# A static order of work made from 23 newly estimated stage durations

**Trace summary.** The page is one execution under the profiler, slowest core; times in us unless marked ns, Lnnn a source line. Parts: engine busy times, 40 slices in busy tenths (PEclk is TensorE's granted clock), DMA queues, the critical chain, the costliest instruction groups (busy, mean ns, idle before and its releaser), DMA issues. The chain is left out here.

```text
span 1294.2 us, 26861 instructions
## 1 busy us (share of the span) xinstructions
PE 1181.3 (91%) x11789; PEld 1103.0 (85%) x11789; DVE 576.7 (45%) x1048; ACT 387.1 (30%) x531; POOL 11.9 (1%) x29
## 2 busy tenths in 40 slices
PE   5679879989977779999999999969999999989997
PEld 3478868878866659999999998959999999989996
DVE  1355966567777563433333335462222222353322
ACT  1343482372221005722222221142222322331121
POOL 0000110000000000000000000000000000000000
PEclk9779989989996659999999999979999999989998
DMA  9802643123260016525333221312332332223201
GB/s 304 255 3 91 137 153 100 55 86 114 80 162 7 2 35 66 150 66 153 90 90 90 89 82 33 98 33 68 95 97 68 94 97 60 74 78 90 72 20 70
DMA packets 191033, 116.76 MB, mean 90 GB/s; under 512 B 36650, under 2 KB 189351, under 8 KB 190678
## 3 DMA queue, kind: packets, MB, share of 16 engines
q1 hardware_dynamic: 190358, 115.16, 32.0%
q0 software_dynamic: 576, 0.14, 0.1%
HBM read 108.31 MB, written 6.96 MB: 89 GB/s over the span
## 5 line engine op out<-in xcount | busy, mean ns | idle before, releaser
L813 PE MATMUL ps<-high_parts,scr_parts 128*128 128x272 f32 x2976 | 577.0, 293 | 16.8 <-DVE hT_parts L2703 8.2
L813 PEld LDWEIGHTS ps<-high_parts,scr_parts 128*128 128x128 f32 x2976 | 474.2, 190 | 22.3 <-issue 8.7
L813 PE MATMUL ps<-hT_parts,scr_parts 128*128 128x272 f32 x1552 | 431.9, 290 | 0.0
L2600 DVE TENSOR_TENSOR scr_parts<-ring,scr_parts 128x1024 fp32r<-128x1024 f32 (+1 forms) x108 | 138.6, 1284 | 338.6 <-ACT scr_parts L1780 335.7
L1780 ACT ACTIVATE scr_parts<-ring 128x1024 fp32r<-128x1024 f32 (+1 forms) x108 | 119.6, 1108 | 566.2 <-PE ps L813 539.9
L813 PEld LDWEIGHTS ps<-hT_parts,scr_parts 128*128 128x128 f32 x1552 | 288.9, 190 | 0.0
L813 PE MATMUL ps<-pj_parts,scr_parts 128*128 128x272 f32 x992 | 168.8, 295 | 5.7 <-DVEq L1910 5.7
L813 PEld LDWEIGHTS ps<-pj_parts,scr_parts 128*128 128x128 f32 x992 | 142.8, 191 | 7.3 <-DVEq L1910 6.4
L813 PE MATMUL ps<-high_parts,pj_parts 128*128 128x272 f32 x352 | 110.7, 315 | 24.9 <-ACT rstd L1651 7.9
L813 PE MATMUL ps<-high_parts,ring_parts 128*128 128x272 f32 x352 | 105.1, 299 | 0.0
L813 PE MATMUL ps<-hT_parts,pj_parts 128*128 128x272 f32 x352 | 105.0, 298 | 0.0
(11 more groups left out here) (323 smaller groups left out, 1079.4 us busy)
## 6 DMA issues: line engine op xcount, KB each, us to landing
ring<-in_w_in_dram SPq DMA_DIRECT2D x62, 512.0 KB, 5.4
ring<-in_ada_w_dram SPq DMA_DIRECT2D x48, 512.0 KB, 5.1
ring<-in_ffn_w_in_dram SPq DMA_DIRECT2D x44, 512.0 KB, 5.0
ring<-in_ffn_w_out_dram SPq DMA_DIRECT2D x16, 384.0 KB, 3.6
ring<-in_ffn_w_out_dram SPq DMA_DIRECT2D x16, 320.0 KB, 4.1
ring<-in_w_out_dram SPq DMA_DIRECT2D x8, 512.0 KB, 4.0
x_scratch<-scr SPq DMA_DIRECT2D x1, 2176.0 KB, 13.1
scr<-x_scratch SPq DMA_DIRECT2D x1, 2176.0 KB, 11.4
```

Of the source, the lines that this page charges most:

```text
L813: return pe.matmul(out, lhsT, rhs, start=start, stop=stop, skip_group_check=True)
L2600: dve.tensor_tensor(lo, src, hi.bitcast(F32), SUB).then_inc(w_split, 1)
```

**Starting point.**

| | before |
|---|---|
| time, median of 3 (lowest to highest) | 1295.23 us (1294.41 to 1298.27) |
| the profiled execution's own time | 1295.95 us |
| its span | 1294.2 us |
| PE busy | 1181.3 us (91%) |
| DVE busy | 576.7 us (45%) |
| ACT busy | 387.1 us (30%) |
| mean granted TensorE clock | 0.937 |

**Reference program.**

```python
def _trunk(x, c, states, P, final_norm_w):
    ...
    hmix = (_rms(x, p['norm1_w']) * (1 + sc1) + sh1).astype(x.dtype)
    y, st = _mixer(hmix, tuple(s[l].astype(jnp.float32) for s in states), p)
    x = x + gt1 * y
    hffn = (_rms(x, p['norm2_w']) * (1 + sc2) + sh2).astype(x.dtype)
    x = x + gt2 * _swiglu(hffn, p['ffn_w_in'], p['ffn_w_out'])
    ...

def _mixer(h, st, p):
    proj = (h @ p['w_in']).astype(jnp.float32)
    ...
    o, S_gdn = _gated_delta(q, k, v, beta, logd, S_gdn)
    ...
    o, S_hg = _hgrn2(jax.nn.silu(...), kg, h_i..., logf, S_hg)
    ...
    y, S_ssd = _ssd_scan(Ch, Bh, xh * dt[..., None], dt * -jnp.exp(p['ssd_a_log']), S_ssd)
    ...
    hh, C_ml, n_ml, m_ml = _mlstm(qm, km, vm, ig, lf, C_ml, n_ml, m_ml)
    ...
    up = jnp.einsum('btnw,nwd->btnd', branches, p['w_branch'].astype(jnp.float32))
    merged = jnp.einsum('btnd,btnd->btd', gates, up)
    y = merged.astype(h.dtype) @ p['w_out']
    return y, (S_gdn, buf_gdn, S_hg, S_ssd, buf_ssd, C_ml, n_ml, m_ml)
```

**Modification.** 23 numbers of `COSTS` get other values. They are used nowhere but in `shared_order`; no instruction is added, removed or altered, and only the order in which each engine meets the stages can differ. Keys are prefixes of stage names; stages of the sample tile with an entry in `SAMPLE_COSTS` are as before.

```diff
-COSTS = {..., "g_lower": 3.0, ..., "g_uc": 0.5, ..., "h_sc": 1.1,
-         "h_add": 1.8, ...
-         "h_g": 3.0, ... "g_y": 1.7, ...
-         "g_tokens": 1.2, "g_rows": 1.6, "g_bcast": 1.0, "g_kk": 0.9, "g_first": 0.8, "g_x": 1.0,
-         "g_sk": 1.2, "g_out": 0.8,
-         "h_kd": 2.0, "h_tok": 1.4, "h_out0": 1.8,
-         "s_bcast": 1.0, "s_out0": 1.1,
-         "m_tok": 1.5, "m_bcast": 0.6, "m_out0": 1.6,
-         "m_denc": 3.1, ...}
+COSTS = {..., "g_lower": 3.6, ..., "g_uc": 0.6, ..., "h_sc": 1.0,
+         "h_add": 1.6, ...
+         "h_g": 2.7, ... "g_y": 1.6, ...
+         "g_tokens": 1.5, "g_rows": 2.2, "g_bcast": 1.6, "g_kk": 1.6, "g_first": 1.2, "g_x": 1.2,
+         "g_sk": 1.8, "g_out": 1.2,
+         "h_kd": 2.6, "h_tok": 1.7, "h_out0": 1.6,
+         "s_bcast": 1.6, "s_out0": 1.3,
+         "m_tok": 1.9, "m_bcast": 1.2, "m_out0": 1.4,
+         "m_denc": 3.4, ...}
```

More of the change, by code:

```diff
@@ L243 @@
 COST = {"pe": 1.2, "dve": 1.2, "act": 0.9}
-COSTS = {"g_scale": 2.3, "g_diff": 1.5, "g_lower": 3.0, "g_upd": 1.9, "g_uc": 0.5, "h_diag": 1.8, "h_sc": 1.1,
-         "h_add": 1.8, "s_diff": 1.4, "s_att": 1.8, "s_conv": 3.6, "g_conv": 3.6, "s_ri": 4.0, "g_l2sq": 2.4, "g_l2m": 2.4,
-         "h_b": 2.2, "h_g": 3.0, "h_ls": 2.6, "h_ln": 2.6, "h_silu": 3.0, "s_rb": 3.0, "g_y": 1.7, "s_w": 6.1, "s_whi": 1.1, "s_wlo": 1.3,
+COSTS = {"g_scale": 2.3, "g_diff": 1.5, "g_lower": 3.6, "g_upd": 1.9, "g_uc": 0.6, "h_diag": 1.8, "h_sc": 1.0,
+         "h_add": 1.6, "s_diff": 1.4, "s_att": 1.8, "s_conv": 3.6, "g_conv": 3.6, "s_ri": 4.0, "g_l2sq": 2.4, "g_l2m": 2.4,
+         "h_b": 2.2, "h_g": 2.7, "h_ls": 2.6, "h_ln": 2.6, "h_silu": 3.0, "s_rb": 3.0, "g_y": 1.6, "s_w": 6.1, "s_whi": 1.1, "s_wlo": 1.3,
@@ L247 @@
          "g_tail": 1.8, "g_silu": 0.8, "s_silu": 0.8,
[L248 to L251, removed]
@@ L252 @@
-         "m_tok": 1.5, "m_scale": 2.0, "m_bcast": 0.6, "m_diff": 0.9, "m_decay": 0.45, "m_qk": 0.5, "m_att": 0.45, "m_out0": 1.6,
-         "m_outc0": 0.6, "m_out1": 0.8, "m_outc1": 1.4, "m_den": 0.8, "m_denc": 3.1, "g_l2r": 2.7, "s_rv": 1.3, "s_rexp": 4.5}
+         "g_tokens": 1.5, "g_rows": 2.2, "g_rowsc": 1.7, "g_bcast": 1.6, "g_decay": 0.66, "g_kk": 1.6, "g_first": 1.2, "g_t1": 0.65, "g_x": 1.2, "g_xc": 0.65,
+         "g_sk": 1.8, "g_skc": 1.2, "g_u": 0.45, "g_out": 1.2, "g_outc00": 0.8, "g_outc10": 0.5, "g_outc01": 1.3, "g_outc11": 1.3,
@@ new lines @@
+         "h_qk": 0.9, "h_dec": 0.66, "h_kd": 2.6, "h_tok": 1.7, "h_tokc": 1.2, "h_out0": 1.6, "h_outc0": 1.1, "h_out1": 0.9, "h_outc1": 1.2,
+         "s_bcast": 1.6, "s_decay": 0.66, "s_cb": 0.8, "s_e": 1.1, "s_q": 0.85, "s_out0": 1.3, "s_outc0": 0.6, "s_out1": 0.5, "s_outc1": 1.9,
+         "m_tok": 1.9, "m_scale": 2.0, "m_bcast": 1.2, "m_diff": 0.9, "m_decay": 0.45, "m_qk": 0.5, "m_att": 0.45, "m_out0": 1.4,
+         "m_outc0": 0.6, "m_out1": 0.8, "m_outc1": 1.4, "m_den": 0.8, "m_denc": 3.4, "g_l2r": 2.7, "s_rv": 1.3, "s_rexp": 4.5}
```

**Forecast.** The prediction took waits between engines from 350 to 450 us, where nothing is saturated, as what could move: minus 5 us of waits plus 3 us of new ones, so 1295.2 - 2 gives 1293 us, between 1284 and 1304 us.

**Effect.** Slower: a run takes 1.1% more time than it did.

The new order made the kernel slower: 1311.05 us median (1308.13 to 1313.36), against 1296.18 us for the kernel before in the same comparison. The ratio is 1.0114 (95% interval 1.0097 to 1.0131), a loss of about 15 us.

What follows compares the result with a forecast made beforehand.

Steps and rivals of the forecast that it cites:

- Where the change can act: Only the stretch of the three chains, about 150 to 500 us, can move; the 800 us behind it keep their order.
- What bounds the kernel there: Projection keeps PE nearly full to 350 us; then to about 450 us nothing is saturated, with 21.2 us of idle PE.
- The sum: In the chains' stretch, minus 5 us of waits plus 3 us of new ones: 2 us net, giving 1293 us.
- single waits of 2.6 and 4.2 us: Waits ahead of the token transposes; one of each kind removed or created, about 7 us either way.
- The preference for g: The largest additions make the g chain look longer, so it is preferred a little in ties and near ties.
- Better durations, better order: New durations nearer in some stages (mLSTM's tokens), farther in others (SSD broadcast); slightly more won than lost, 2 us net.
- The way to the other side: g listed before its inputs are ready, PE and DVE wait, mLSTM ends 10 us later: 1305 us; slower by over 0.3%: 0.29.

Runs made afterwards that it cites:

- The three lists without a loss: New durations only behind the last projection tile, only behind mix 17, or only for h, SSD and mLSTM, otherwise the kernel before: 1297.5, 1297.0, 1296.8 us.

**Why the prediction was wrong.**

The prediction was 1293 us, between 1284 and 1304, with 37% for faster and 29% for slower. The kernel took 1311 us.

The changed numbers are durations that `shared_order` assumes while the kernel is built. It puts the stages of three chains (g is gated delta, h is HGRN2, the third is SSD and then mLSTM) and the matmuls of one projection into a single list, which every engine follows. The main cause of the loss is the part of this list ahead of the last projection tile. There the new numbers place 28 more g and h stages; the tile comes later, and mLSTM, which needs it, starts 22.6 us later and ends 15.0 us later, alone at the end. With that part of the list made from the old numbers and the rest from the new ones the kernel took 1297.5 us, the other way round 1308.2 us.

- **Where the change can act.** The prediction said that only the stretch of the chains, up to about 500 us, can move. That was right: from the last chain stage to the end of the span it is 816.0 us before and 816.9 us after.
- **What bounds the kernel there: the step that failed.** The prediction looked for the effect from 350 to 450 us, where PE idles 21.2 us of 100, and took the time ahead of it, with PE nearly full, as settled. It was the reverse. New durations for the stages listed behind the last projection tile cost nothing (1297.5 us); new ones ahead of it cost about 11 of the 15 us (1308.2 us). The loss is decided where PE is nearly full, by what fills it. There the order decides whether PE works on the projection, whose last tile the mLSTM chain waits for, or on g and h stages.
- **The sum.** The prediction counted single waits of 2.6 and 4.2 us, one removed and one created, net minus 2 us. How it split them, 5 us won and 3 us lost, was a guess that no row bears out. No such wait carries the loss. The first mLSTM stage starts 22.6 us later (365.0 instead of 342.4 us), because 28 more g and h stages stand ahead of the last projection tile's result. The clock has little part in it: from 150 to 350 us it was 0.95 before and 0.94 after, about 2 us by an estimate (200 us times 0.01). mLSTM then takes 7.6 us less, with those stages out of its way, and the last chain stage ends 15.0 us later. These two terms, plus 22.6 and minus 7.6, are the sum that was missing. That the early list is the cause is shown by the exchange of the two halves; that the shorter mLSTM is due to the stages done early is read from the traces and was not isolated.
- **The preference for g.** The prediction saw that the longer g durations push the g chain forward and called it a small gain, as g has the most stages. With the g durations alone new the kernel took 1311.4 us, with all others alone new 1296.8 us. So there is no loss without the g numbers, and with them alone it is as large. But it does not come about in the same way there: only 12 more stages stand ahead of the last projection tile, the three chains end within 4.4 us of each other, and about 8 us (an estimate) go with a granted clock of 0.81 over 50.9 us where it was 0.97 after the change. What brought that clock down stays open. The g chain was ahead in time already: before, its last update ended at 473.8 us and the last chain stage at 478.2 us. After the change g ends at 457.1 us, h at 469.9 us and mLSTM at 493.2 us, so what g and h won was of no use, and PE had less to do beside mLSTM: it idles 33.9 us of 127.4 there, before 27.9 us of 135.2.
- **Better durations, better order.** The prediction weighed which durations had come nearer to the rows. One of its readings was wrong: it took a broadcast of 1.12 us at 393.20 us for one of SSD and called the old 1.0 us nearer than the new 1.6 us. All SSD stages stand ahead of the first mLSTM stage, which was at 342.4 us; the row is mLSTM's broadcast, assumed at 0.6 us before and at 1.2 us now, and the new number is the nearer one. But nearness doesn't decide it. `shared_order` takes the locally best stage in each step, and the work that a chain still has ahead of it counts only with a weight of 0.003. Its own arithmetic can be put to the two finished lists (this was computed, not run), each list in its own order, starts taken as the latest of engine, chain and needs: with the old durations the last chain stage ends at 377 in the old list and 389 in the new one; with the new durations at 389 and 399. The new list is the longer one by 10 to 12 us whichever durations are right; the traces show 15. With the old durations it also puts the first mLSTM stage 20.5 us later in the new list, where the trace shows 22.6. Of the other lists, the one with new numbers only ahead of the last tile gets 10 us more than the old list and the one that prefers the last tile 13 us more, and the traces show 8.2 and 12.8 us. The three lists without a loss get 3 us less to 2 us more. Only the list with the g durations alone new escapes it: 4 us more, where the trace shows 14.
- **The way to the other side.** The prediction named the chain that ends late, mLSTM, but by three waits of 3.4 us in front of empty engines (1305 us). The chain was right; the cause was a gate, the last projection tile, that opens late, and the size was too small. Nor is the gate all: with the last projection tile preferred, mLSTM started 10.5 us earlier than after the change and ended at 474.3 us, yet g then ended at 487.5 us instead of 457.1 and h at 490.9 us instead of 469.9, and the kernel took 1311.1 us. Before, the three chains end within 4.4 us of each other (g 473.8, h 477.6, mLSTM 478.2). Hurrying one chain late in the list did not bring back that early end.

**What to carry to other kernels.**

Where several chains share engines and one of them starts behind other work, find the event that opens that chain and its length from there, and compare these two between orders; a stretch in which an engine is full can hold the loss as well as one with gaps. A list made by a greedy rule is a new list after every change of its numbers, better numbers too: replay the old and the new list under the same durations and compare the last ends before trusting it; a difference of 10 us or more showed on the chip here, one of 4 us or less said nothing. And note when every chain ends, not only the last one: chains that end early have taken engine time that the last one needed, while precedence for the last one delays the others, here h by 21.0 us for 18.8 us won by mLSTM.

**What the runs showed of the hardware.**

TensorE's granted clock is at its lower level where the chains run out: from 440 to 478 us it was 0.50 before and 0.50 after the change, that is 1.2 GHz, with PE busy 31.9 and 30.6 us of 38 on small matmuls. So the time by which mLSTM ends late is spent at half the clock. The Trainium skill, "TensorE: Matmul & The Clock Gate", What's actually happening, gives two states, 1.2 GHz for an idle or cold engine and 2.4 GHz for a busy or warm one. This trace agrees on the level. But the low level goes here with a PE that the profile counts as busy for 84% and 80% of the time, so a stretch that looks busy can still run at half the clock.

A value between the levels can be a mixture of both. In the kernel with only the g durations new, the clock of 0.81 from 290 to 340.9 us is made of stretches like these two, the first of them with PE busy throughout (window and length, PE, PEld, DVE, ACT, POOL, clock, DMA share, GB/s):

```profile
315.00:321.00 6.00, 6.00 (x30) 3.50 (x33) 3.49 (x10) 0.14 (x1) 0.00 (x0) 0.50 0.00 0
324.00:342.00 18.00, 16.93 (x284) 14.31 (x282) 12.86 (x27) 6.79 (x13) 0.00 (x0) 1.00 0.55 177
```
